# Memory key projection: the samples' outer product of a turn moves from behind its own pair's second high part to behind the next pair's first high part, on ScalarE

**Profiler page.** One profiled execution on the slowest core, in us unless ns is written; L12 is line 12 of the kernel. 1 busy time (PEld: TensorE's weight loads), 2 busy tenths in 40 slices (PEclk: granted clock), 3 DMA queues, 4 the chain that ended last, 5 costly groups with the idle time before them and its releaser, 6 DMA issues. The chain is left out here.

```text
span 3622.9 us, 80465 instructions
## 1 busy us (share of the span) xinstructions
PE 3360.7 (93%) x33259; PEld 3188.3 (88%) x33259; DVE 1979.4 (55%) x2779; ACT 1169.2 (32%) x1569; POOL 76.7 (2%) x114
## 2 busy tenths in 40 slices
PE   8999999888788779899989998999999999899997
PEld 8899999755677778899975998999999999899997
DVE  4222444455666666433223339889898988333334
ACT  4111111255343535323113224343434343222223
POOL 0000000000011000000000000000000000000000
PEclk9999999889899999999999998999999999999999
DMA  4699322488100345222256322323232323654543
GB/s 179 253 351 349 126 93 93 182 333 338 56 0 0 129 165 212 102 93 82 93 222 254 117 93 102 129 107 127 105 127 107 125 110 103 205 125 89 117 80 104
DMA packets 129477, 523.15 MB, mean 144 GB/s; under 512 B 12578, under 2 KB 16931, under 8 KB 98899
## 3 DMA queue, kind: packets, MB, share of 16 engines
q1 hardware_dynamic: 122306, 497.71, 39.3%
q0 software_dynamic: 7056, 23.93, 1.7%
HBM read 486.20 MB, written 35.39 MB: 144 GB/s over the span
## 5 line engine op out<-in xcount | busy, mean ns | idle before, releaser
L2510 PE MATMUL ps<-x_ops_hi,w_slots_b 128*128 128x260 f32 x2816 | 383.2, 283 | 2.1 <-DVE w_slots_b L2379 1.9
L2510 PEld LDWEIGHTS ps<-x_ops_hi,w_slots_b 128*128 128x128 f32 x2816 | 356.1, 189 | 3.0 <-DVE w_slots_b L2379 2.3
L180 ACT ACTIVATE whi_a<-raw 128x2048 fp32r<-128x2048 f32 x50 | 95.8, 1916 | 521.5 <-PE ps L282 500.0
L282 PE MATMUL ps<-h_hi,whi_a 128*128 128x260 f32 x1600 | 208.7, 286 | 14.0 <-DVE h_lo L375 11.4
L282 PEld LDWEIGHTS ps<-h_hi,whi_a 128*128 128x128 f32 x1600 | 200.5, 192 | 15.9 <-issue 15.9
L2575 ACT ACTIVATE whi_g<-raw 128x1536 fp32r<-128x1536 f32 (+1 forms) x64 | 88.4, 1382 | 381.2 <-PE ps L2660 324.2
L2510 PE MATMUL ps<-x_ops_hi,w_slot_a 128*128 128x260 f32 x1408 | 199.8, 285 | 9.3 <-ACT w_slot_a L2319 8.3
L282 PE MATMUL ps<-h_hi,wlo_a 128*128 128x260 f32 x1600 | 206.9, 283 | 0.0
L282 PE MATMUL ps<-h_lo,whi_a 128*128 128x260 f32 x1600 | 204.7, 283 | 0.0
L282 PEld LDWEIGHTS ps<-h_hi,wlo_a 128*128 128x128 f32 x1600 | 197.4, 189 | 3.2 <-issue 3.2
L282 PEld LDWEIGHTS ps<-h_lo,whi_a 128*128 128x128 f32 x1600 | 197.1, 189 | 1.6 <-issue 1.6
(11 more groups left out here) (437 smaller groups left out, 6252.2 us busy)
## 6 DMA issues: line engine op xcount, KB each, us to landing
raw<-w SPq DMA_DIRECT2D x174, 1024.0 KB, 4.9
bulk<-kc SPq DMA_DIRECT2D x128, 512.0 KB, 6.5
bulk<-w SPq DMA_DIRECT2D x42, 1024.0 KB
raw<-w SPq DMA_DIRECT2D x48, 768.0 KB, 6.7
raw<-vc SPq DMA_DIRECT2D x64, 512.0 KB, 6.0
page_ring<-vc SPq DMA_DIRECT2D x64, 512.0 KB, 6.2
mem_ring<-mkc SPq DMA_DIRECT2D x8, 2048.0 KB, 18.4
mem_ring<-mvc SPq DMA_DIRECT2D x8, 2048.0 KB, 11.0
```

Of the source, the lines that this page charges most:

```text
L180: act.activation(whi[:, u, :], raw[:, u, :], ACT.Copy).then_inc(whi_done, 1)
L282: mm = pe.matmul(bank[2 * u + i][:, 0:m], wt[:, u, k * 128:k * 128 + 128], at[:, k, a:a + m], start=(step == 0), stop=(step == 3 * KT - 1))
L2510: mm = pe.matmul(ps[:, 4 * (b % 2) + BANK[p], 0:HALF], to[:, wn, k * 128:k * 128 + 128], xs[:, p, k, :], start=(n == 0 and k == 0), stop=( ...
```

**Timings so far.**

- time, 3 runs: 3626.53 us median (3626.51 to 3627.09)
- profiled execution: 3624.64 us, span 3622.9 us, mean granted clock 0.968
- TensorE busy: 3360.7 us (93%)
- VectorE busy: 1979.4 us (55%)
- ScalarE busy: 1169.2 us (32%)
- loop of the key projection: about 1243 to 1321 us of the span

**Task.**

```python
memn = _rmsnorm(mem_prompt, norm_mem_g[l])
mk = (memn @ w_ck[l]).reshape(b, MEM_TOKENS, CROSS_HEADS, CROSS_HEAD_DIM)
...
def step(S, inp):
    rt, wt, kt, vt, at, bt = inp
    S = (S * wt[:, :, None, :]
         + jnp.einsum('bhij,bhj->bhi', S, at)[..., None] * bt[:, :, None, :]
         + vt[..., None] * kt[:, :, None, :])
    return S, jnp.einsum('bhij,bhj->bhi', S, rt)
```

**Patch.** In `project`, the calls of `step_act` (which only the key projection has) are moved. The outer product of part 1 leaves the code ahead of the loop; in the loop the outer product of part t - 1 stands between the two high parts of turn t, where that of part t stood behind both; the last part's stands behind the loop. Number, operands and waits of the instructions are those of before.

```diff
@@ -336,8 +336,6 @@
                         if step_act:
                             step_act(act, 0)
                         weight_hi(act, whi, g0 + 3, 1, h0 + 1)
-                        if step_act:
-                            step_act(act, 1)
                     if soft:
                         weight_hi(act, whi, g0 + 2, 0, h0 + 1)
                         soft.exps(act)
@@ -345,8 +343,8 @@
                     with act.Fori(2 if soft or (stat and not squared) else 1, n // 2) as t:
                         for u in range(2):
                             weight_hi(act, whi, t * 2 + (g0 + u), u, t + h0)
-                            if step_act and u:
-                                step_act(act, t)
+                            if step_act and not u:
+                                step_act(act, t - 1)
                             if tail:
                                 act.wait_ge(out_done, t * 2 + (j0 + u + 1))
                                 tail.square(act, tile_of(tail.x, t * 2 + (u - 2)), u, t * 2 + (u + s0_ - 2))
@@ -354,6 +352,8 @@
                                     act.wait_ge(kept[u], t * 16)
                                     act.activation(tile_of(tail.x, t * 2 + (u - 2)), tile_of(tail.x, t * 2 + (u - 2)), ACT.Copy,
                                                    scale=vt[:, bass.ds(VEC["g_ffn"] + t * 2 + (u - 2), 1)])
+                    if step_act:
+                        step_act(act, n // 2 - 1)
                     if tail:
                         for u in range(2):
                             act.wait_ge(out_done, j0 + n + u + 1)
```

**Forecast.** It took the loop through ScalarE's outer product and VectorE as the bound, afterwards VectorE and TensorE about equally. Saving 9.2 - 0.5 + some 0.1 in each turn, about 9 us, it predicted 3617.6 us, between 3615.5 and 3621.0.

**Effect.** The kernel needs nearly the same time, 0.32% less.

The changed kernel took 3611.03 us (median of 8 runs, 3608.42 to 3617.54). The kernel before took 3622.5 us (median of 8, 3617.19 to 3627.09). Three of these eight are the runs known before the prediction (3626.51, 3626.53 and 3627.09); the five new ones are 3617.19 to 3624.45, median 3620.24. The ratio of the medians of eight is 0.9968, 95% interval 0.9958 to 0.9978: faster by 8 to 15 us.

A forecast was written before the change was run, and what follows sets the result against it.

The forecast's parts named there:

- The outer product lies on the loop: ScalarE/VectorE loop: outer product (2.03 us) awaits VectorE's read and delays the next first high part; VectorE idles 1.55 us a turn.
- VectorE and TensorE limit about equally: Changed loop's turn: VectorE needs about 11.65 us, TensorE at most 11.78 if its passes run on without a restart.
- The second high part has room: ScalarE, behind the moved outer product: second high part ends near 1270.2 us, VectorE wants it at 1271.2, 1 us spare.
- The loads come in time: Weight loads in the loop: they land 5.0 us after the low part, in time for the first high part.
- under 1 us spare: First high part in the loop: the margin by which its load was to land in time.
- The way to a slower kernel, loads of 8.5 us: Loads landing in 8.5 us, not 5.0: second high part 2.8 us late each turn, 7 us more, 3634 us.
- About 9 us, all on the path: Whole stage: 9.2 us wait gone, 0.5 lost in first turn, some 0.1 gained each turn; next stage waits for its end.

**Why the mechanism and the saving were right and the forecast time was 6.6 us too high.**

- **The main cause.** In the kernel before, ScalarE's in-order queue held the next pair's first high part behind an outer product that could start only when VectorE had read the last one out of the single buffer. VectorE then waited 1.42 to 1.55 us in each of six turns, 9.2 us in all, for that high part. The change lets the high part run ahead: a turn went from 13.24 to 11.60 us and the stage from 97.45 to 88.46 us, 8.99 us less. With the order of before but a slot of its own for each part's outer product, so that it waits for nothing, the stage was 89.12 us and the ratio to before 0.9978 (0.9969 to 0.9987). The wait in front of the high part was what cost, not the place of the work.
- **"The outer product lies on the loop" was right.** Four further small activations behind each outer product lengthened VectorE's wait by 0.57 us and the turn of the order of before by 0.58 us, and the changed kernel's turn by nothing.
- **"VectorE and TensorE limit about equally" was right.** The forecast gave VectorE a turn of 11.65 us and TensorE at most 11.78. The turn is 11.60 us, and TensorE's six passes, which start 1.92 us apart, fill 11.52 of it. VectorE is the one that closes the loop: in the kernel with a slot for each part, VectorE's step that adds the outer product started 0.11 us later and the turn was 0.11 us longer. So at most some 0.08 us a turn is left to gain on VectorE alone; that is an estimate from these two numbers.
- **"The second high part has room" was right, but with less room than said.** The forecast gave it 1 us. In the trace it ended 0.2 us before VectorE asked for it. The forecast put the freeing of its buffer at the outer product's end, 1268.3 us; in that same turn of before TensorE's last pass on the buffer ends at 1266.59 + 2.08 = 1268.67. In the changed kernel ScalarE waits 0.6 us for TensorE between the outer product and this high part. The four added activations took up this wait, and the 0.2 us stayed.
- **"The loads come in time" was right**: 5.0 us to landing, as before. ScalarE waits for them about 5 us a turn, off the path. The first high part ended at 1262.44 us, just as the outer product could start (1262.41), so of the forecast "under 1 us spare" nothing was left there; VectorE took the high part 2.2 us later. The way to a slower kernel, loads of 8.5 us, did not occur. Its price was rough: a load asked for at 1259.16 us would have put the second high part at 1259.16 + 8.5 + 1.92 + 2.03 + 1.92 = 1273.5 us, 2.3 and not 2.8 us late.
- **"About 9 us, all on the path" was right, though its terms do not add up to it.** The forecast's terms, 9.2 - 0.5 + 6 x 0.1, make 9.3 and not the 8.9 that it took off. Measured, the 9.2 us of waiting went down to 0.64 us, in the first turn (forecast: 0.5 left), and the five steady turns gained 0.09 us each beyond the wait (forecast: 0.1 in each of six): 8.99 us in the stage. That its 8.9 lies so near is in part luck. The part behind the stage took 0.2 us more. The changed kernel beside 33 runs of before on one chip was 8.9 us faster (3611.52 against 3620.43 us, ratio 0.9975, 0.9966 to 0.9984).
- **The step that failed was the level of before, from which the saving was taken.** The forecast of 3617.6 us, at least 3615.5, was 3626.53 less 8.9, and its range took 3626.53 as known, because three runs lay within 0.6 us of each other. Five further runs of the same kernel have the median 3620.24, and 33 more on one chip 3620.43 (3614.99 to 3626.25). The level was wrong by about 6 us, and the forecast time with it: 3620.43 - 8.9 is 3611.5 us, and 3611.03 was measured. Why the first three runs lay so high stays open.
- **No second effect is shown.** The changed kernel is 11.5 us below the median of the eight runs of before, but these eight hold the three high ones; it is 9.2 us below the median of the other five. In two traces of the changed kernel the part behind the stage took 2296.1 and 2298.8 us, against 2295.9 before, so no trace shows a further gain of 2.5 us. Where the stage begins, which the change doesn't touch, six traces lie between 1218.9 and 1229.6 us, the trace of before latest of all.

**What to carry to other kernels.**

Look at what a queue waits for just ahead of the instruction that others wait for: an engine that is 32% busy can still hold up the loop when a wait that isn't urgent stands before work whose data are long there. Either move the waiting work behind the urgent one or give it a buffer of its own; both gave nearly the same here (88.5 and 89.1 us). When a change is worth 0.25%, forecast the difference and not only the time: three runs that agreed within 0.02% lay 0.17% above the median of the 33 that followed.

**What the runs showed of the hardware that I had not expected.**

**Small activations with a constant scale took less time than those with a scale pointer.** The outer product's eight take 334 ns each and 2.03 us together, so one starts every 0.24 us. The four added, the same size but with a constant scale, take 241 ns each and 0.68 us together, one every 0.15 us. (The eight also signal a semaphore each and the four do not; no run parts the two.) The Trainium skill, in "ScalarE: Activation LUTs", section "What ACT_TABLE_LOAD costs", has 186 ns + 0.833 ns per element, some 93 ns more for each pointer operand, and an overlap of some 93 ns between neighbours. An estimate from that page is 332 and 239 ns for 64 elements, and 2.00 and 0.68 us for the groups; the traces agree (334 and 241 ns, 2.03 and 0.68 us).

**Two executions differed well ahead of the changed stage.** While the samples' attention reads its pages, the granted clock was not the same in two executions although no instruction differs there. The windows view over this stretch, from the same first to the same last product (columns: window, length, busy us of PE, PEld, DVE, ACT and POOL with counts, granted clock, DMA share, GB/s), of the kernel before:

```profile
698.00:904.50 206.50, 172.79 (x2479) 111.14 (x2470) 117.30 (x271) 107.17 (x235) 5.39 (x10) 0.90 0.91 347
```

and of the kernel before with the four activations, whose key projection began 10.7 us earlier:

```profile
693.90:895.50 201.60, 164.65 (x2471) 107.94 (x2467) 116.63 (x269) 107.29 (x235) 5.41 (x10) 0.94 0.92 354
```

The mean clock is 0.90 against 0.94 of full speed, a mix of the 2.4 and the 1.2 GHz level; TensorE is busy 8 us less in the second, and the stretch is 4.9 us shorter. What makes it differ from one execution to the next was not looked for and stays open.
